# VectorE's side duties go in pairs behind the softmax of every other attention unit, and loads, a wait and two square roots change places

## The diff under test

- Attention: `extra` is called after even units only, there for the unit before and the unit itself, and once more at the end for the last unit. The closing of a group of eight heads moves from two units behind its last to three, and ScalarE's exponential for it moves along.
- Start: the identity (64 KB) is loaded by itself; x comes next, then one weight tile, then ctx, then the rest of the constants (1.05 MB), then the second weight tile. VectorE and TensorE wait for each part where they use it.
- Start of layer 1 of the first model: ScalarE takes the square root for row 1 behind the eviction of row 0's turned stream, and no longer before its last eviction of memory values.
- End of the experts: TensorE reads the number of overflow blocks before it waits for the last output's eviction.

```diff
--- before.py
+++ after.py
@@ -335,7 +335,7 @@
     tp_full, tp_free = sem("tp_full"), sem("tp_free")
     sc_full, sc_free = sem("sc_full"), sem("sc_free")
     dve_step = sem("dve_step")
-    const_in, bias_clear = sem("const_in"), sem("bias_clear")
+    ident_in, const_in, bias_clear = sem("ident_in"), sem("const_in"), sem("bias_clear")
     par_in = sem("par_in")
     c_in, x_in, ctx_in = sem("c_in"), sem("x_in"), sem("ctx_in")
     cols_clear, cols_dve = sem("cols_clear"), sem("cols_dve")
@@ -582,7 +582,7 @@
                 pe.wait_ge(c_ready, 1)
                 for j in range(4):
                     ada(g + j)
-                pe.wait_ge(const_in, 16)
+                pe.wait_ge(ident_in, 16)
                 turn_mod_columns()
                 g += 4
                 pe.wait_ge(x_in, 16)
@@ -929,12 +929,11 @@
                 for u in range(UNROLL):
                     expert(u, i, False)
 
-            pe.wait_ge(m_ye, B0 + E)
-
             o = ov[l]
             slots = [(G0 + 3 * E + k) % RING for k in range(3)]
             pe.wait_ge(dest_ready, l + 1)
             n_over = pe.value_load(ovid[0:1, 8:9], min_val=0, max_val=8)
+            pe.wait_ge(m_ye, B0 + E)
             with pe.If(n_over > 0):
                 with pe.Fori(0, OVERFLOW[l]) as j:
                     pe.wait_ge(o["rows_T"], j + 1)
@@ -1238,10 +1237,12 @@
                      + [d["denseB"][l][j] for j in MEM_K])
             if l == 0:
                 dense(lambda i: tiles[i], 4, baseA[l])
-                sp_.dma_start(cst[:, :], d["consts"]).then_inc(const_in, 16)
+                sp_.dma_start(ident, d["consts"][:, 0:P]).then_inc(ident_in, 16)
                 sp_.dma_start(S[:, 0:2, :], d["x"].rearrange("(t p) n -> p t n", p=P)).then_inc(x_in, 16)
+                dense(lambda i: tiles[4 + i], 1, baseA[l] + 4)
                 sp_.dma_start(S[:, 2:4, :], d["ctx"].rearrange("(t p) n -> p t n", p=P)).then_inc(ctx_in, 16)
-                dense(lambda i: tiles[4 + i], 2, baseA[l] + 4)
+                sp_.dma_start(cst[:, P:], d["consts"][:, P:]).then_inc(const_in, 16)
+                dense(lambda i: tiles[5 + i], 1, baseA[l] + 5)
                 sp_.dma_start(lnB[:, :, :], d["mem_2"].rearrange("(t p) n -> p t n", p=P)).then_inc(mem_rows, 16)
                 sp_.dma_start(nmem_rows[0:16, :], d["norm_mem_w_2"].rearrange("l (c p) -> (l c) p", p=P)
                               ).then_inc(mem_rows, 16)
@@ -1474,7 +1475,7 @@
                 nk = P * nkc(n)
                 A(sbuf_p[:, i % 2, 0:nk], sbuf_s[:, i % 2, 0:nk], ACT.Exp, bias=nm[:, n, h:h + 1],
                   accum_out=rsum[:, n, h:h + 1]).then_inc(p_ready, 1)
-                if sink and i >= heads and (i - 1) % heads == 0:
+                if sink and i >= heads and (i - 2) % heads == 0:
                     for_dve(lambda: A(esk, esk, ACT.Exp))
                 if serve:
                     serve(i)
@@ -1518,8 +1519,9 @@
 
             for t in range(4):
                 turned_stream(t)
-                if l > 0 and t < 2:
-                    root_of_row(t + 2)
+                if l > 0:
+                    for row in ((1, 2), (3,), (), ())[t]:
+                        root_of_row(row)
             if l == 0:
                 act.wait_ge(mem_rows, 16 * 7)
                 for t in range(NX):
@@ -1648,8 +1650,6 @@
             values_out(1)
             root_of_row(0)
             values_out(2)
-            if l < DEPTH - 1:
-                root_of_row(1)
             values_out(3)
             act.wait_ge(sc_free, T["sc"])
             act.dma_start(kv_d[l][:, 2048:4096], values).then_inc(kv_out, 16)
@@ -1819,7 +1819,7 @@
 
 
             per = 512 // hw
-            lag = min(2, per // 2)
+            lag = min(3, per // 2)
 
             def close(i):
 
@@ -1863,8 +1863,11 @@
                     tell(ts(nm[:, n, h:h + 1], mx[:, 0:1], -1.0, None, ALU.mult), nm_ready)
                 if i >= per and (i - lag) % per == per - 1:
                     close(i - lag)
-                if extra:
-                    extra(i)
+                if extra and i % 2 == 0:
+                    for at in range(max(i - 1, 0), i + 1):
+                        extra(at)
+            if extra:
+                extra(len(units) - 1)
             for i in range(len(units) - lag, len(units)):
                 if i % per == per - 1:
                     close(i)
@@ -1969,8 +1972,8 @@
                 for j in range(4):
                     add_bias(j)
                 tell(V.tensor_copy(mx[:, 1:2], mx[:, 0:1]), cols_ready)
+                mod_columns(0, 1)
                 dve.wait_ge(const_in, 16)
-                mod_columns(0, 1)
 
             def take_kv(t):
                 bank = acc_job()
```

## The program it belongs to

```python
for l in range(DEPTH):                                   # first model, x and ctx
    mod_x = silu(c) @ w_ada[l] + b_ada[l]                # 6 rows that shift and scale
    hx, hc = x * (1 + sc1) + sh1, ctx * (1 + mod_c[1]) + mod_c[0]
    q, k, v, cb, cc, cx, gu, gv = split(h @ w_in[l])     # rope on q and k
    att = softmax([sink, q @ k.T * scale + mask]) @ v    # 8 heads of 64, rows in blocks of 128
    loc = [cb * short_conv(cc * cx), gelu(gu) * (gm_ws @ layer_norm(gelu(gv)) + gm_bs)]
    x = layer_norm(ALPHA * x + g1 * ([att, loc] @ w_out[l]))     # ctx too in layer 0
    x = layer_norm(ALPHA * x + g2 * hier_moe(x * (1 + sc2) + sh2))  # 32 experts, top 2
for l in range(DEPTH):                                   # second model, x only
    x = x + [window attention, forgetting attention, ssd] @ w_out_2[l]
    x = x + memory_cross_attention(x, mem)
```

## The kernel as it stood

| | |
|---|---|
| median of three runs | 2341.66 us |
| the profiled execution | 2343.07 us |
| its span | 2341.3 us |
| TensorE matmul busy | 2064.3 us (88%) |
| VectorE busy | 787.4 us (34%) |
| ScalarE busy | 473.7 us (20%) |
| chain that ended last | TensorE 68%, DMA 21%, VectorE 6%, ScalarE 3%, issue 2% |
| DMA rate in the first slice of 58.5 us | 370 GB/s |

### Profiler output for the unedited kernel

The page is one execution under the profiler, slowest core; times in us unless marked ns, Lnnn a source line. Parts: engine busy times, 40 slices in busy tenths (PEclk is TensorE's granted clock), DMA queues, the critical chain, the costliest instruction groups (busy, mean ns, idle before and its releaser), DMA issues.

```text
span 2341.3 us, 30152 instructions
## 1 busy us (share of the span) xinstructions
PE 2064.3 (88%) x11971; PEld 1225.4 (52%) x11972; DVE 787.4 (34%) x1836; ACT 473.7 (20%) x1059; POOL 189.9 (8%) x240
## 2 busy tenths in 40 slices
PE   6999999788987788989877877798999999999997
PEld 3556565444443334767433334344775575775574
DVE  1355574111111106557211111114456413456413
ACT  1142112111111111421211111112123112123122
POOL 1000001111111110000111111111000000000000
PEclk8999999999999999989999999999999999999999
DMA  9235649999999994476999999997343333342230
GB/s 370 108 127 205 273 155 376 423 403 407 395 425 427 425 395 168 189 306 216 425 424 425 424 425 425 425 386 297 147 163 114 105 143 144 144 163 111 106 144 18
DMA packets 62728, 640.95 MB, mean 274 GB/s; under 512 B 15852, under 2 KB 16276, under 8 KB 24096
## 3 DMA queue, kind: packets, MB, share of 16 engines
q1 hardware_dynamic: 41584, 588.39, 60.9%
q0 software_dynamic: 19984, 44.74, 5.4%
q10 hardware_dynamic: 1056, 6.37, 0.7%
HBM read 622.50 MB, written 44.17 MB: 285 GB/s over the span
## 4 chain that ended last, share of the span: by engine, by line
PE 68%; DMA 21%; DVE 6%; ACT 3%; issue 2%; SPq 0%; POOL 0%; POOLq 0%; DVEq 0%; ACTq 0%
DMA ring<-in_moe 18%; PE ps L854 17%; PE ps L989 10%; PE ps L506 9%; PE ps L1003 6%; PE ps L1102 5%; PE ps L494 3%; PE ps L683 3%; PE ps L528 2%; PE ps L1174 2%; PE ps L860 2%; PE ps L759 2%; DVE scr L1767 2%; PE ps L857 1%; PE ps L555 1%
## 5 line engine op out<-in xcount | busy, mean ns | idle before, releaser
L854 PE MATMUL ps<-ring,scr 128*64 128x256 f32 (+1 forms) x4800 | 687.2, 441 | 108.6 <-DMA ring<-in_moe 59.6
L854 PEld LDWEIGHTS ps<-ring,scr 128*64 128x64 f32 x4800 | 345.5, 140 | 429.7 <-issue 165.0
L989 PE MATMUL ps<-ring,hT 128*128 128x512 f32 (+1 forms) x576 | 243.2, 573 | 2.4 <-ACT hT L1492 2.4
L1767 DVE TENSOR_TENSOR scr<-ps,scr 128x512 f32<-128x512 f32 (+3 forms) x98 | 54.7, 558 | 488.3 <-PE ps L854 408.5
L506 PE MATMUL ps<-ring,hT 128*128 128x512 f32 (+1 forms) x512 | 201.6, 552 | 9.9 <-ACT hT L1514 6.5
L2426 DVE COPY scr<-ps 128x1024 f32<-128x1024 f32 x64 | 78.4, 1225 | 372.4 <-PE ps L854 337.3
L1390 POOL DMA_INDIRECT ys_scratch<-scr,ytab x128 | 125.1, 977 | 836.4 <-DVE scr L2426 800.6
L989 PEld LDWEIGHTS ps<-ring,hT 128*128 128x128 f32 x576 | 106.4, 190 | 113.7 <-issue 108.2
L506 PEld LDWEIGHTS ps<-ring,hT 128*128 128x128 f32 x512 | 98.1, 195 | 103.8 <-issue 93.2
L1003 PE MATMUL ps<-hT,ring 128*128 128x256 f32 x640 | 148.3, 386 | 0.0
L1462 ACT ACTIVATE scr<-ps 128x256 f32<-128x256 f32 (+2 forms) x168 | 71.3, 436 | 314.7 <-PE ps L494 314.6
(11 more groups left out here) (331 smaller groups left out, 2091.7 us busy)
## 6 DMA issues: line engine op xcount, KB each, us to landing
ring<-in_moe SPq DMA_DIRECT2D x192, 2048.0 KB, 15.2
ring<-in_denseB SPq DMA_DIRECT2D x48, 2048.0 KB, 7.6
ring<-in_denseA SPq DMA_DIRECT2D x36, 2048.0 KB, 15.6
scr<-ys_scratch POOLq DMA_DIRECT2D x6, 1024.0 KB, 7.6
modB<-mod_scratch POOLq DMA_DIRECT2D x10, 512.0 KB, 11.6
ring<-kv_scratch SPq DMA_DIRECT2D x2, 2048.0 KB, 8.1
tok_scratch<-hb POOLq DMA_DIRECT2D x6, 512.0 KB, 2.9
memT_scratch<-modB ACTq DMA_DIRECT2D x2, 1024.0 KB, 6.7
```

What stands on the lines that cost most here:

```text
L854: last = mm(out, lhs(c)[:, 0:64], w(c)[:, half * q:half * (q + 1)], start=(c == 0), stop=(c == n - 1))
L989: last = mm(T["open"][:, 0:cols], hT16[:, c, t * P:(t + 1) * P], w[:, c, 0:cols], start=(c == 0), stop=(c == DC - 1))
L1767: return V.tensor_tensor(out, a, b, op)
```

## Timing with the edit

The edit cost 0.75% of the run time.

The changed kernel takes 2361.42 us (median of five runs, 2353.33 to 2364.39), the kernel before in the same comparison 2342.15: the ratio is 1.0075, 95% interval 1.0059 to 1.0091, 19 us slower. The profiled execution took 2364.39 us, the slowest of the five; its span is 2362.6. The diff moves one square root, that of row 1; the roots of rows 2 and 3 keep their places.

The account below looks back on a forecast made before the run. TensorE and the weight stream were taken to bound the kernel, with VectorE 34% busy and only its latency mattering. The terms 3.3 + 1.5 + 3.5 - 1.5 + 1.5 gave 8.3 us gained, so 2333.4 us, range 2326 to 2339.5.

Parts of the forecast that it names:

- delay the odd ones, which have slack: Attention, layer 0: paired duties start even units' softmaxes sooner and delay odd ones, which have slack; 1.5 us gained.
- the 1.5 us that I counted as gained in the second model's attentions: Second model's attentions: they already keep TensorE near 98% busy, and the change still gains 1.5 us.
- The other side: Two duties, up to 4 us, between a pair's softmaxes delay some 40 odd exponentials by half a microsecond: 2348 us; slower 0.05.
- the gelu: Layer 1's attention: gelu comes behind the third unit's softmax, not the second unit, about 2.5 us later, costing 1.5 us.
- The first attention of layer 0: TensorE waits 9.6 us for exponentials there; paired duties start even units' softmaxes sooner, 1.5 us gained.
- The loads: Start: constants leave the way of x, 2.8 us, and the first product starts about 3.3 us earlier.
- The root: Into layer 1: with the root behind row 0's eviction, the product comes 3.2 us sooner.
- the early read: Into layer 1: the earlier read of the overflow count adds 1 us of gain.
- row 1's root: Into layer 1: row 1 still waits for its root, which takes some back, leaving 3.5 us in all.

## Looking back

### Why the prediction was wrong

The forecast was 2333.4 us with a range of 2326 to 2339.5; measured were 2361.42.

- **Main cause: both units' duties between the two softmaxes of a pair, in the second model's forgetting attentions.** TensorE turns the weights of unit i, runs a filling product, and then wants the weights of unit i+1. In the forgetting attention the kernel before put 2.9 us of duties between the two softmaxes, the changed one 5.4 us (eviction 0.69, convolution 1.67, decays 1.14, convolution 1.67, from the start of the first to the start of the next softmax). The odd unit's exponential comes up to 2 us too late, and TensorE's waits in the two attentions go from 2.2 us each to 6.0 and 6.4. With the pairing alone put into the kernel before it took 2361.01 us; with the whole change but for the pairing in this attention it took 2347.62 us. So 13.8 us are there, the largest single piece. They are a piece of more than the net 19.2: without its attention part the change took 2330.32 us, so that part cost 31.1 us in all, and the remaining 17.3 are the pairing in the other attentions, the later close, and what these undo of the lead that the loads gave.
- **The step that failed** is the claim that paired duties start the even units' softmaxes sooner and only "delay the odd ones, which have slack", and with it the 1.5 us that I counted as gained in the second model's attentions. The odd ones had none: the pairing alone cost 18.8 us. The other side was named, two duties of up to 4 us between a pair's softmaxes, but mis-sized in three ways. I counted one convolution step for a pair where units 5 to 12 have one each. I took it as half a microsecond in some 40 pairs; in the forgetting attentions it was four pairs in one and three in the other, with waits of 0.3 to 2.0 us. And its price does not come out of its own terms: 40 times 0.5 is 20 us, which on 2333.4 makes 2353 and not 2348; measured were 2361.42. I gave being slower 5%. That TensorE is near 98% busy there said that little was to be gained, and I did not read it as that much was to be lost.
- **The later close** was in the diff and in no term of my sum. Alone it takes 2347.91 us, 5.7 us more than the kernel before. In the first attention of layer 0 TensorE waits 3.25 us for the bank of weighed values, at a pair that has no filling product in its second unit.
- **Layer 1's first attention.** I priced the gelu, which an odd unit asks for and ScalarE serves at that unit, at 1.5 us. The attention was 4.7 us longer in the changed kernel and 3.7 us with the pairing alone. Around the gelu, up to 967 us, TensorE's waits for exponentials grew by 1.2 us (0.50 and 1.59 in place of one of 0.93), so that term was about right. What I left out is further on: waits of 1.61 and 0.50 us at later pairs, where ScalarE waits for VectorE's softmax and no gelu is near, the same mechanism as in the forgetting attentions, and 0.9 us for the bank that the later close holds.
- **The first attention of layer 0**, where I counted 1.5 us gained by the pairing: TensorE's waits for exponentials fell from 7.2 to 6.8 us with the pairing alone, 0.4 us. Its place there went back by 5.2 us between 203 and 245 us, but the change without any pairing went back by 4.5 us over the same stretch, and both had a mean granted clock of 0.86 from 203 to 262 us where the kernel before had 0.91. So this loss is not shown to be the pairing's.
- **The loads** gained more than the 3.3 us counted, and by another path. I had the first product follow x, which the constants held up by 2.8 us. x did land 2.7 us sooner, but the eviction that needs it began only 0.9 us sooner, as it then waited for VectorE. The 4.4 us by which the first product moved came from its weight tile: before, it landed at 39.0 us, and the product began at 39.06, while the first row tile had been evicted by about 34.9. I had read the eviction of two row tiles as that of one, which left only 1.3 us to the tile. On top of it TensorE came out of its wait at half clock before and ran the next 5 us at it; that made the lead 7.1 us in this execution (6.8 without the attention part), of which 1.1 to 1.6 us are spread, as two kernels with the old order of loads show.
- **The root and the early read** were right in mechanism. The wait into layer 1 fell by 3.3 us where 3.2 were counted, and 0.7 was lost again, as counted, but not by row 1's root: TensorE did not wait for it, it ran more of its first products at half clock. The early read, counted as 1 us, shortened the wait behind the last expert of layer 0 by 0.7 us, and 1.7 us more came from a stretch at half clock that the kernel before has behind that wait and the changed kernel has not. With loads, root and early read alone the kernel took 2330.32 us, 11.9 us less than before, where 6.8 were counted; the profiled execution, the slowest of its four, shows 7.1 of them.
- **What stays open.** The parts by themselves make -11.9 + 18.8 + 5.7 = +12.6 us, the whole +19.2. By the traces the lead of the loads goes fully before 245 us in the changed kernel and partly without the attention part, and TensorE's clock falls more often in the changed kernel's second forgetting attention (2107.9 and 2155.7 us) than in any other of the profiled executions. The difference is also not much larger than the spread of single runs of the changed kernel (2353 to 2364 us). It was not taken apart further.

### What to carry to other kernels

Side duties on an engine that is a third busy are not free: price them per gap, between two results that the bounding engine waits for, and add up the fullest gap (here 5.4 us where 2.9 had fitted), not the mean. Moving a duty to another unit also moves what hangs on it: a request that another engine serves in a fixed order, and the release of a buffer; each of these needs its own line in the sum. And a change made of several parts is best timed in parts: the loads, the root and the early read alone were 11.9 us faster.

### What the runs showed that was not expected

A short wait can cost more than itself. TensorE's granted clock went to 0.50 (1.2 GHz) at 1783.6 us, just after a wait of 1.68 us, and again at 2155.7 us after one of 1.96 us, and a filling product of 3.70 us took 5.40 there; in the kernel before it did so at neither place. It does not follow each such wait. A wait of 2.2 us at the start of the forgetting attention stands in the kernel before and in the changed one, in both layers: behind it the clock fell in both kernels in the first layer (1740.7 and 1746.1 us), and only in the changed kernel in the second (2107.9 us). With the pairing alone the first of these attentions had the new waits, 1.67 us among them, and kept 1.00 throughout. So the waits themselves are shown to come from the pairing, and how many of the clock's falls come with them differs from execution to execution. The Trainium skill, "TensorE: Matmul & The Clock Gate", Part 1 on the clock gate, says that the default state is throttled and that activity releases the throttle, with 1.2 and 2.4 GHz as the two states. These traces agree with the two states: the windows have 0.50 and 1.00.

At the start the same thing worked the other way: with the first product at 34.63 us in place of 39.06, the granted clock was 1.00 from 31 to 60 us in place of 0.77, and the lead grew from 4.4 to 7.1 us by 45 us.
